# One layer on eight cores: the cumulative sum in single passes, two weight units in places of their own, the last norm in another order

## The chip, the cores and the metric

The kernel runs on one Trainium2 chip, on 8 cores at once. No core talks to another: each computes 64 of the 512 tokens of the result, and recomputes what it needs of the others. The metric is the time of one execution in device microseconds, taken on the slowest core; the median of three runs of the kernel before is 637.8 us (637.25 to 638.26).

On each core five engines run their own instruction streams: TensorE (PE; its weight loads are listed as PEld), VectorE (DVE), ScalarE (ACT), GpSimd (POOL) and SyncE (SP), which only issues transfers here. They are tied together by semaphores that the program sets and waits for. An engine takes its instructions in order, so what stands behind a waiting one waits too.

## The reference

One encoder layer in float32, with x of 512 tokens by 1024 channels:

```python
x = layer_norm(ALPHA * x + 0.5 * swiglu(x, ffn1_...), ln1_g, ln1_b)
x = layer_norm(ALPHA * x + hybrid_mixer(x, ...), ln2_g, ln2_b)
x = layer_norm(ALPHA * x + memory_cross_attention(x, mem, ...), ln3_g, ln3_b)
x = layer_norm(ALPHA * x + 0.5 * swiglu(x, ffn2_...), ln4_g, ln4_b)
```

A layer norm takes `(x - mean) * rsqrt(var + eps) * g + b` over the channels. In the mixer stand two attentions, gated and merged. One of them, the forgetting attention ("fox"), adds a decay to its scores:

```python
c = jnp.cumsum(jax.nn.log_sigmoid(f_logit), axis=1)      # over the 512 tokens, for each of 8 heads
s = q @ k.T * scale + c[query] - c[key]                  # then a causal softmax
```

## The kernel before

**Number format.** A matrix product in full float32 width is avoided almost everywhere. Instead an operand is split: ScalarE rounds it to its high part (`high`, line 1419, and `prep_to`, line 1579, for weights), VectorE subtracts that from the operand and so gets the low part (`low`, line 1829). TensorE multiplies the parts in single passes, high by high, high by low and low by high.

**Stages.** Up to about 350 us every core runs the first FFN for all tokens, each core with the tokens turned so that its own 64 come first. Then come the memory keys, the mixer, the memory attention and the second FFN, the latter two for the core's own 64 tokens alone. The change lies in this second part.

**The weight stream.** All weights from the mixer on come as one stream of 70 units of 1 MB each, numbered 0 to 69 in the order of their use (`STREAM`, line 118). SP issues them in order (line 670). Each unit goes to a place in on-chip memory (`slots`, line 139): a unit takes the place that has been free the longest, in a first-in, first-out list of 7 places to which a few more are added at certain units (`NEW_RAW`). Before SP issues a unit it waits until the unit that was in its place has been used by TensorE (`w_used`), or, for the first in a place, for whatever was in that memory before. Units 12 and 13 are the third gate tile, 14 is the second half of the fox values (`fox_v1`), 15 and 16 the fourth gate tile. Unit 22 is the first in place 7 and waits for the fox scores. When a unit has landed, ScalarE splits it half by half into `w_high`, VectorE makes `w_low` in place, and TensorE uses both. Six units are used unsplit.

**The cumulative sum.** The forget logits come out of a product for all tokens (lines 1133 and 1134: 16 passes of 512 columns). VectorE and ScalarE make the log gate `ls` of them, which the trace calls `forget_gate`, a tile of 128 partitions by 4 blocks of 8 heads (lines 2192 to 2199, 1645 to 1647). TensorE then multiplies it with `later`, a table of zeros and ones, in full float32 width: four products of 512 columns, one for each block of 128 tokens (line 1163). ScalarE takes the result into the decay rows (`decay_hi`). TensorE's order around it is: queries of the window attention (`swa_q`), cumulative sum, second half of the fox keys (`fox_keys(1)`), turning of the queries, fox queries.

**The end.** The second FFN's down projection uses units 59 to 69. Behind its last units come the residual sums in two halves of 512 channels, the statistics, and the norm (`own_layer_norm`, line 2299): each half is centred and multiplied by the gain (line 2317), then multiplied by the root that GpSimd makes of the variance (line 823) and given its bias (line 2324). SP stores each half when it is done (line 680). Gain and bias of this norm are loaded by SP behind the last unit of the stream (lines 676, 677).

## Time and profile before

| | us |
|---|---|
| median of three runs (lowest to highest) | 637.8 (637.25 to 638.26) |
| the profiled execution | 637.35 |
| its span, slowest core (7) | 635.5 |
| spans of the eight cores | 631.2 to 635.5 |
| busy on core 7: PE, PEld, DVE, ACT, POOL | 615.2, 531.0, 513.1, 371.9, 106.8 |

The span runs from the first instruction of a core to its last; the time of an execution is a little longer. "Busy" is the sum of the durations of an engine's instructions. TensorE's ends are modelled and neighbouring instructions overlap, so that a row with a length of 0.39 us can be followed by the next after 0.23 us: the distance between starts is what one costs. The PEclk of a stretch is the clock that TensorE was granted, where 1.00 is 2.4 GHz and 0.50 is 1.2 GHz. A DMA share is the mean busy share of the core's 16 DMA engines. In rows of single instructions the number at the start is the time since the start of the span; a bracket at the end gives the idle time of the engine just ahead of the row, and what ended it.

### The profile page before, as it was taken

The numbers are of one execution on the slowest core, as the hardware profiler recorded it, in microseconds if no ns is written. First come the engines' busy times: TensorE is split into PE (matmuls) and PEld (weight loads), VectorE is DVE, ScalarE is ACT, GpSimd is POOL, SyncE is SP. The second block draws the span as 40 slices with busy tenths as digits, with TensorE's granted clock in tenths as the row PEclk, the third lists the DMA queues.
The fourth block names the chain that finished last, engine by engine and source line by source line (L and its number), as shares of the span: only waits on it lengthen the run. The fifth ranks groups of instructions, "written<-read, shape, count | busy, mean of one in ns | idle before, by whom it ended". The sixth has DMA issues, their size and how long they took to land.

```text
span 635.5 us, 9457 instructions; the slowest of 8 cores (631.2 to 635.5 us)
## 1 busy us (share of the span) xinstructions
PE 615.2 (97%) x3684; PEld 531.0 (84%) x3684; DVE 513.1 (81%) x612; ACT 371.9 (59%) x507; POOL 106.8 (17%) x92
## 2 busy tenths in 40 slices
PE   6999999999999999999999999999999999999994
PEld 5888999999999999999988997688677668677863
DVE  3586998699789979978886975756679988898887
ACT  3545655455455444654554664777587467788871
POOL 0040240433154042306100400000000000000000
PEclk9999999999999999999999999999999999999998
DMA  8859956895797499459956784556999999999980
GB/s 249 261 129 322 199 132 169 261 226 141 247 193 199 92 328 212 122 142 300 197 190 233 224 284 185 198 199 205 333 277 319 345 332 333 349 344 345 339 281 18
DMA packets 34299, 150.23 MB, mean 236 GB/s; under 512 B 3888, under 2 KB 3888, under 8 KB 24784
## 3 DMA queue, kind: packets, MB, share of 16 engines
q1 hardware_dynamic: 24848, 120.47, 55.8%
q0 software_dynamic: 9408, 29.17, 22.2%
q8 instruction: 29, 0.48, 0.3%
q14 instruction: 14, 0.11, 0.1%
HBM read 127.34 MB, written 2.36 MB: 204 GB/s over the span
## 4 chain that ended last, share of the span: by engine, by line
PE 79%; issue 14%; DVE 3%; DMA 2%; ACT 1%; POOL 0%; POOLq 0%; SPq 0%; DVEq 0%; ACTq 0%
PE bank L924 29%; PE bank L850 9%; PE bank L843 9%; PE bank L844 9%; PE bank L845 9%; PE bank L1072 3%; PE bank L1073 3%; DMA raw<-in_ffn_plain 2%; PE bank L1068 1%; PE bank L869 1%; DVE w_low L1830 1%; PE bank L1312 1%; PE bank L1163 1%; PE bank L1331 1%; PE bank L1227 1%
## 5 line engine op out<-in xcount | busy, mean ns | idle before, releaser
L1830 DVE TENSOR_TENSOR w_low<-w_raw,w_high 128x1024 fp32r<-128x1024 f32 x128 | 148.2, 1218 | 25.2 <-ACT w_high L1579 25.0
L1579 ACT ACTIVATE w_high<-w_raw 128x1024 fp32r<-128x1024 f32 x128 | 125.5, 1049 | 2.5 <-DMA w_raw<-in_stream 2.4
L1830 DVE TENSOR_TENSOR ring_lo<-raw,ring_hi 128x1024 fp32r<-128x1024 f32 x60 | 84.1, 1404 | 31.4 <-ACT ring_hi L1417 31.2
L1417 ACT ACTIVATE ring_hi<-raw 128x1024 fp32r<-128x1024 f32 x60 | 63.3, 1058 | 49.2 <-DMA raw<-in_ffn_groups 19.6
L924 PE MATMUL bank<-xT_hi,ring_lo 128*128 128x256 f32 x288 | 81.5, 283 | 0.0
L924 PE MATMUL bank<-xT_lo,ring_hi 128*128 128x256 f32 x288 | 81.5, 283 | 0.0
L924 PE MATMUL bank<-xT_hi,ring_hi 128*128 128x256 f32 x288 | 81.4, 283 | 0.0
L924 PE MATMUL bank<-x_s,ring_hi 128*128 128x256 f32 x432 | 78.4, 283 | 0.0
L924 PEld LDWEIGHTS bank<-x_s,ring_hi 128*128 128x128 f32 x432 | 68.3, 192 | 1.1
L924 PE MATMUL bank<-x_s,ring_lo 128*128 128x256 f32 x216 | 61.1, 283 | 0.0
L1072 PE MATMUL bank<-w_high,x_pair 128*128 128x512 f32 (+1 forms) x148 | 57.8, 394 | 0.1
L924 PEld LDWEIGHTS bank<-xT_lo,ring_hi 128*128 128x128 f32 x288 | 55.3, 192 | 0.4
L924 PEld LDWEIGHTS bank<-xT_hi,ring_hi 128*128 128x128 f32 x288 | 55.3, 192 | 0.4
L1073 PE MATMUL bank<-w_low,x_pair 128*128 128x512 f32 (+1 forms) x148 | 55.6, 380 | 0.0
L924 PEld LDWEIGHTS bank<-xT_hi,ring_lo 128*128 128x128 f32 x288 | 55.3, 192 | 0.0
L1417 ACT ACTIVATE ring_hi<-wd 128x1024 fp32r<-128x1024 f32 x28 | 29.6, 1056 | 26.1 <-PE bank L924 10.6
L1981 DVE TENSOR_TENSOR xa<-xa,bank 128x512 f32<-128x512 f32 x66 | 42.1, 679 | 0.0
L924 PEld LDWEIGHTS bank<-x_s,ring_lo 128*128 128x128 f32 x216 | 41.4, 192 | 0.0
L1830 DVE TENSOR_TENSOR ring_lo<-wd,ring_hi 128x1024 fp32r<-128x1024 f32 x28 | 34.2, 1221 | 5.4 <-ACT ring_hi L1417 5.4
L1459 ACT ACTIVATE corner<-bank 128x512 f32<-128x512 f32 x27 | 16.1, 597 | 38.3 <-PE bank L924 38.3
L1072 PEld LDWEIGHTS bank<-w_high,x_pair 128*128 128x128 f32 x148 | 27.9, 188 | 7.7 <-issue 1.4
L1073 PEld LDWEIGHTS bank<-w_low,x_pair 128*128 128x128 f32 x148 | 27.9, 188 | 4.9 <-issue 0.2
(317 smaller groups left out, 1424.5 us busy)
## 6 DMA issues: line engine op xcount, KB each, us to landing
w_raw<-in_stream SPq DMA_DIRECT2D x70, 1024.0 KB, 12.9
raw<-in_ffn_groups SPq DMA_DIRECT2D x36, 512.0 KB, 6.6
wd<-in_ffn_w_down SPq DMA_DIRECT2D x10, 1024.0 KB, 8.5
t<-in_ffn_w_down SPq DMA_DIRECT2D x10, 512.0 KB, 10.2
raw<-raw POOLq DMA_DIRECT2D x9, 512.0 KB, 5.0
raw<-gate_t POOLq DMA_DIRECT2D x9, 512.0 KB, 7.0
raw<-in_ffn_plain SPq DMA_DIRECT2D x8, 512.0 KB, 8.2
t<-wd POOLq DMA_DIRECT2D x5, 512.0 KB, 9.5
```

The source lines that it names most:

```text
L843: pe.matmul(dst, hi, mhi, start=start, stop=False)
L844: pe.matmul(dst, hi, mlo, start=False, stop=False)
L845: return pe.matmul(dst, lo, mhi, start=False, stop=stop)
L850: mm = pe.matmul(dst, a, b, start=False, stop=True, skip_group_check=True)
L924: mm = pe.matmul(dst, a[:, k, cols], b[:, k, :], start=fresh, stop=True, skip_group_check=True)
L1072: pe.matmul(dst, act_pair, hi[:, j, cols], start=start, stop=False)
L1073: return pe.matmul(dst, act_pair, lo[:, j, cols], start=False, stop=stop)
L1417: nc.scalar.activation(dst, src, copy).then_inc(unit_hi, 1)
L1459: nc.scalar.activation((corner_0, corner_1, corner_2)[i][:, :], bank(g % 2), copy).then_inc(snap, 1)
L1579: nc.scalar.activation(w_highs[HIGH_SLOT[u]][:, cols], w_raw[W_SLOT[u]][:, cols], copy).then_inc(w_hi, 1)
L1830: nc.vector.tensor_tensor(dst, src, hi.bitcast(F32), ALU.subtract).then_inc(done, 1)
L1981: nc.vector.tensor_tensor(dst, dst, product_bank(q, bb), ALU.subtract if q in (4, 5) else ALU.add)\
```

## The change

Four things are changed.

1. The cumulative sum's left operand is split: ScalarE makes `ls_hi`, VectorE `ls_lo`, and `later` is declared as an operand of single passes. TensorE multiplies both parts with it, eight single passes in place of four products of full width.
2. Units 13 and 14 get places of their own, 13 and 14, in memory that is free for a while (`z_p`, `z_q`). These places are used once and don't enter the list. Unit 13 waits until the turned queries and the decay rows have been read, unit 14 until the cumulative sum is done. For the completion of these two loads, semaphores of the first FFN are used further.
3. SP loads gain and bias of the last norm when the last unit has landed, no longer right behind its issue.
4. In the last norm both halves are centred first, then both are normalised.

```diff
@@ -132,22 +132,24 @@
 AHEAD_NORM, AHEAD_GATE, AHEAD_HIGH, AHEAD_LOW, AHEAD_UP = 5, 2, 2, 3, 4
 
 
-EARLY_RAW, NEW_RAW = 7, {22: (7,), 24: (9,), 28: (10, 8), 43: (11,), 45: (12,)}
+EARLY_RAW, NEW_RAW = 7, {13: (13,), 14: (14,), 22: (7,), 24: (9,), 28: (10, 8), 43: (11,), 45: (12,)}
+USED_ONCE = (13, 14)
 EARLY_HIGH, NEW_HIGH = 4, {U["mem_q"] + 1: (4, 5)}
 
 
-def slots(units, early, new):
+def slots(units, early, new, used_once=()):
 
     where, before, last, oldest_first = {}, {}, {}, list(range(early))
     for u in units:
         oldest_first = list(new.get(u, ())) + oldest_first
         at = oldest_first.pop(0)
-        oldest_first.append(at)
+        if at not in used_once:
+            oldest_first.append(at)
         where[u], before[u], last[at] = at, last.get(at), u
     return where, before
 
 
-W_SLOT, W_BEFORE = slots(range(W_UNITS), EARLY_RAW, NEW_RAW)
+W_SLOT, W_BEFORE = slots(range(W_UNITS), EARLY_RAW, NEW_RAW, USED_ONCE)
 HIGH_SLOT, HIGH_BEFORE = slots(SPLIT_UNITS, EARLY_HIGH, NEW_HIGH)
 W_COUNT = {u: 16 * sum(W_SLOT[m] == W_SLOT[u] for m in range(u + 1)) for u in range(W_UNITS)}
 RAW_SLOTS = max(W_SLOT.values()) + 1
@@ -244,6 +246,8 @@
 
 
 RAW_SLOT, RAW_COUNT, RAW_BEFORE = raw_tables()
+for _i, _at in enumerate(USED_ONCE):
+    W_COUNT[_at] += max(RAW_COUNT[_key] for _key in RAW_SLOT if RAW_SLOT[_key] == 4 + _i)
 
 
 def program(nc, t, out):
@@ -330,7 +334,8 @@
         eps = place("eps", [P, 1], F32)
 
 
-        raw_places = (z_r, z_r + 8192, z_r + 16384, z_raw, z_v, z_lo, z_lo + 8192, z_a + 4096, z_p, z_h, z_xl + 8192, z_km, z_xh)
+        raw_places = (z_r, z_r + 8192, z_r + 16384, z_raw, z_v, z_lo, z_lo + 8192, z_a + 4096, z_p, z_h, z_xl + 8192, z_km, z_xh,
+                      z_p, z_q)
         w_raw = [place(f"w_raw{i}", [P, UNIT], F32, at)
                  for i, at in enumerate(raw_places)]
         w_lows = [place(f"w_low{i}", [P, UNIT], F32R, at) for i, at in enumerate(raw_places)]
@@ -362,7 +367,7 @@
         prob_sT = place("prob_sT", [P, PAIRS, P], F32, z_k + 2048)
         prob_f = place("prob_f", [P, PAIRS, SEQ], F32, z_xl + 8192)
         prob_fT = place("prob_fT", [P, 2, TB, P], F32, z_q)
-        later = place("later", [P, TB, SEQ], F32, z_q)
+        later = place("later", [P, TB, SEQ], F32R, z_q)
         gates = place("gates", [CHUNK, 2 * D], F32, z_xl)
         merged = place("merged", [CHUNK, D], F32, z_q + 4096)
         vm = place("vm", [P, MB, D], F32, z_xh)
@@ -397,6 +402,8 @@
         assert z <= z_h + 8192
         fz, fa, fl, ls = (place(f"forget_{name}", [P, TB, FOX_HEADS], F32, z_k + 2048 + 4 * TB * FOX_HEADS * i)
                           for i, name in enumerate(("z", "abs", "log", "gate")))
+        ls_hi, ls_lo = (place(f"ls_{name}", [P, TB, FOX_HEADS], F32R, z_k + 2048 + 4 * TB * FOX_HEADS * i)
+                        for i, name in ((4, "hi"), (5, "lo")))
         top_s, ntop_s, sum_s, esink, inv_s = (place(f"{name}_s", [P, PAIRS], F32) for name in ("top", "ntop", "sum", "esink", "inv"))
         top_f, ntop_f, sum_f, inv_f = (place(f"{name}_f", [P, PAIRS], F32) for name in ("top", "ntop", "sum", "inv"))
         top_m, ntop_m, sum_m, inv_m = (place(f"{name}_m", [CHUNK, MEM_HEADS], F32) for name in ("top", "ntop", "sum", "inv"))
@@ -431,7 +438,7 @@
         memT_spilled, memT_back = sem("memT_spilled"), sem("memT_back")
 
 
-        w_landed = [sem(f"w_landed{i}") for i in range(RAW_SLOTS)]
+        w_landed = [sem(f"w_landed{i}") for i in range(USED_ONCE[0])] + landed[4:6]
         w_hi, w_lo, w_used = sem("w_hi"), sem("w_lo"), sem("w_used")
         rows_lo_out, tile_out = sem("rows_lo_out"), sem("tile_out")
         bias_rows_in, bias_rows_low, decay_hi_out, decay_lo_made = (sem(n) for n in ("bias_rows_in", "bias_rows_low", "decay_hi_out",
@@ -663,6 +670,11 @@
                     sp.wait_ge(w_used, used_count(U["gates3"] + 1))
                 elif W_SLOT[u] == 10:
                     sp.wait_ge(f_probT, PAIRS)
+                elif W_SLOT[u] == 13:
+                    sp.wait_ge(swa_turned, 1)
+                    sp.wait_ge(decay_out, 2)
+                elif W_SLOT[u] == 14:
+                    sp.wait_ge(f_products, 3)
                 elif W_SLOT[u] == 11:
                     sp.wait_ge(m_scores, 2)
                 else:
@@ -672,7 +684,7 @@
                     sp.dma_start(gate_rows[P - R_LOW:P, 0, :], t["bias_rows"][P - R_LOW:P, :]).then_inc(tables_in, 16)
                     for name in TABLES[1:]:
                         sp.dma_start(tables[name][:, :, :], t[name]).then_inc(tables_in, 16)
-            sp.wait_ge(own_norm, 4)
+            sp.wait_ge(w_landed[W_SLOT[W_UNITS - 1]], W_COUNT[W_UNITS - 1])
             sp.dma_start(gain[:, :], t["ln4_g"].to_broadcast([CHUNK, D])).then_inc(last_gains, 16)
             sp.dma_start(bias[:, :], t["ln4_b"].to_broadcast([CHUNK, D])).then_inc(last_gains, 16)
             for half in range(2):
@@ -1157,10 +1169,11 @@
             own_tile(T_SWA_Q, U["swa_q"], x_pair)
 
 
-            pe.wait_ge(ls_made, 1)
+            pe.wait_ge(ls_made, 3)
             pe.wait_ge(later_in, 16)
             for b in range(TB):
-                mm = pe.matmul(bank(4)[0:FOX_HEADS, :], ls[:, b, :], later[:, b, :], start=b == 0, stop=b == TB - 1)
+                pe.matmul(bank(4)[0:FOX_HEADS, :], ls_hi[:, b, :], later[:, b, :], start=b == 0, stop=False)
+                mm = pe.matmul(bank(4)[0:FOX_HEADS, :], ls_lo[:, b, :], later[:, b, :], start=False, stop=b == TB - 1)
             mm.then_inc(f_products, 1)
 
             fox_keys(1, (2, 5))
@@ -1645,6 +1658,8 @@
             nc.scalar.activation(fl[:, :, :], fa[:, :, :], ACT.Exp, scale=-1.0).then_inc(f_log, 1)
             act.wait_ge(f_log, 1)
             nc.scalar.activation(fl[:, :, :], fl[:, :, :], ACT.Ln, bias=1.0).then_inc(f_log, 1)
+            act.wait_ge(ls_made, 1)
+            high(ls_hi[:, :, :], ls[:, :, :], ls_made)
             low_rows(T_SWA_Q, U["swa_q"] + 1)
             prep_to(U["fox_q"])
             fox_keys_out(0)
@@ -2198,6 +2213,8 @@
             dve.wait_ge(f_log, 2)
             nc.vector.scalar_tensor_tensor(out=ls[:, :, :], in0=fz[:, :, :], scalar=0.0, in1=fl[:, :, :], op0=ALU.min,
                                            op1=ALU.subtract).then_inc(ls_made, 1)
+            dve.wait_ge(ls_made, 2)
+            low(ls_lo[:, :, :], ls[:, :, :], ls_hi[:, :, :], ls_made)
             add_rows(T_SWA_Q, own_q[0:CHUNK, 0, :])
             split_to(U["fox_q"])
             dve.wait_ge(decay_hi_out, 1)
@@ -2305,12 +2322,17 @@
                     dve.wait_ge(own_gains, 32 * (n + 1))
                 else:
                     dve.wait_ge(last_gains, 32)
-                for half in range(2):
-                    centred_half(n, half)
-                    normal_half(n, half)
                 if n < 2:
                     for half in range(2):
+                        centred_half(n, half)
+                        normal_half(n, half)
+                    for half in range(2):
                         x_low_half(n, half)
+                else:
+                    for half in range(2):
+                        centred_half(n, half)
+                    for half in range(2):
+                        normal_half(n, half)
 
             def centred_half(n, half):
                 dst = columns_half(x_own, half)
```

How the instructions move is seen at three places. The first is ScalarE around the log gate; `forget_log` is the logarithm, `rows_lo` the low rows of the window queries, `w_high` the splitting of the fox queries' first unit. Before:

```order
L1645 ACT_TABLE_LOAD
L1645 ACTIVATE forget_log<-forget_abs 128x32 [waits f_abs]
L1647 ACT_TABLE_LOAD
L1647 ACTIVATE forget_log<-forget_log 128x32 [waits f_log]
L1615 ACTIVATE rows_lo<-bank 64x512 [waits w_used]
L1579 ACTIVATE w_high_128<-w_raw_106 128x1024 [waits w_used,w_landed5]
L1579 ACTIVATE w_high_128<-w_raw_106 128x1024 [waits w_used]
```

After:

```order
L1658 ACT_TABLE_LOAD
L1658 ACTIVATE forget_log<-forget_abs 128x32 [waits f_abs]
L1660 ACT_TABLE_LOAD
L1660 ACTIVATE forget_log<-forget_log 128x32 [waits f_log]
L1433 ACTIVATE ls_hi<-forget_gate 128x32 [waits ls_made]
L1628 ACTIVATE rows_lo<-bank 64x512 [waits w_used]
L1592 ACTIVATE w_high_132<-w_raw_106 128x1024 [waits w_used,w_landed5]
L1592 ACTIVATE w_high_132<-w_raw_106 128x1024 [waits w_used]
```

One operation has come in, which waits for VectorE (`ls_made`), ahead of the copy that waits for TensorE.

The second place is SP's stream from unit 11 to unit 18, one row for each. `w_raw_101` is place 0, `w_raw_107` place 6, `w_raw_114` and `w_raw_115` are the new places 13 and 14. Before:

```order
L670 DMA w_raw_105<-in_stream 128x2048 [waits w_used]
L670 DMA w_raw_106<-in_stream 128x2048 [waits w_used]
L670 DMA w_raw_107<-in_stream 128x2048 [waits w_used]
L670 DMA w_raw_101<-in_stream 128x2048 [waits w_used]
L670 DMA w_raw_102<-in_stream 128x2048 [waits w_used]
L670 DMA w_raw_103<-in_stream 128x2048 [waits w_used]
L670 DMA w_raw_104<-in_stream 128x2048 [waits w_used]
L670 DMA w_raw_105<-in_stream 128x2048 [waits w_used]
```

After:

```order
L682 DMA w_raw_105<-in_stream 128x2048 [waits w_used]
L682 DMA w_raw_106<-in_stream 128x2048 [waits w_used]
L682 DMA w_raw_114<-in_stream 128x2048 [waits decay_out,swa_turned]
L682 DMA w_raw_115<-in_stream 128x2048 [waits f_products]
L682 DMA w_raw_107<-in_stream 128x2048 [waits w_used]
L682 DMA w_raw_101<-in_stream 128x2048 [waits w_used]
L682 DMA w_raw_102<-in_stream 128x2048 [waits w_used]
L682 DMA w_raw_103<-in_stream 128x2048 [waits w_used]
```

Units 13 and 14 (third and fourth row) wait for other things than a used place, and the places 6, 0, 1, ... come two units later in the row, so that each of them is asked for by a unit that is two further on.

The third place is VectorE at the last norm, from the statistics on; `mv` holds mean and variance, `veps` goes to GpSimd. Before:

```order
L2295 BN_STATS stats<-xa 64x6 [waits tile_out]
L2301 BN_AGGR mv<-stats 64x2 [waits dve_step]
L2303 TENSOR_SCALAR veps<-mv 64x1 [waits own_mean]
L2317 SCALAR_TENSOR_TENSOR xa<-xa,mv,gain 64x512 [waits last_gains]
L2324 SCALAR_TENSOR_TENSOR xa<-xa,rstd_own,bias 64x512 [waits own_centred,own_rstd]
L2317 SCALAR_TENSOR_TENSOR xa<-xa,mv,gain 64x512
L2324 SCALAR_TENSOR_TENSOR xa<-xa,rstd_own,bias 64x512 [waits own_centred,own_rstd]
```

After:

```order
L2312 BN_STATS stats<-xa 64x6 [waits tile_out]
L2318 BN_AGGR mv<-stats 64x2 [waits dve_step]
L2320 TENSOR_SCALAR veps<-mv 64x1 [waits own_mean]
L2339 SCALAR_TENSOR_TENSOR xa<-xa,mv,gain 64x512 [waits last_gains]
L2339 SCALAR_TENSOR_TENSOR xa<-xa,mv,gain 64x512
L2346 SCALAR_TENSOR_TENSOR xa<-xa,rstd_own,bias 64x512 [waits own_centred,own_rstd] x2
```

The second centring has moved ahead of the first normalising; the centrings wait for the gain only, the normalisings for the root.

## Rows read from the trace of the kernel before

**Rows 1.** Spans of the cores, each with its mean granted TensorE clock:

```profile
core 7: 635.5 us, clock 0.994
```

**Rows 2.** Busy us by stretch: length, PE PEld DVE ACT POOL, clock, DMA share, GB/s.

```profile
428.00:433.00 5.00, 5.00 (x30) 4.29 (x28) 2.38 (x3) 0.92 (x2) 0.00 (x0) 1.00 0.00 0
...
464.00:600.00 136.00, 133.15 (x678) 103.38 (x677) 120.23 (x146) 102.20 (x146) 3.09 (x4) 1.00 0.99 336
```

**Rows 3.** Waits of TensorE between 400 and 628 us: total, times, longest.

```profile
PE bank L1096 <- DVE xa L2324: 1.2, 2, 1.0
...
PE bank L843 <- DVE w_low L1830: 0.3, 1, 0.3
```

**Rows 4.** ScalarE in order of time: start, length, engine, line, operation, idle before.

```profile
449.22 2.01 ACT L1579 ACTIVATE w_high<-w_raw 128x1024 fp32r<-128x1024 f32 x2 [1.09 <-DMA w_raw<-in_stream]
...
456.30 2.07 ACT L1420 ACTIVATE vf<-bank 128x512 f32<-128x512 f32 x4 [5.07 <-PE bank L845]
```

**Rows 5.** The same view of VectorE and ScalarE, around the last unit.

```profile
612.62 11.44 DVE L1830 TENSOR_TENSOR w_low<-w_raw,w_high 128x1024 fp32r<-128x1024 f32 x10
...
619.46 2.01 ACT L1579 ACTIVATE w_high<-w_raw 128x1024 fp32r<-128x1024 f32 x2 [1.30 <-DMA w_raw<-in_stream]
```

**Rows 6.** All engines around the cumulative sum, in order of time.

```profile
399.29 0.23 ACT L1647 ACTIVATE forget_log<-forget_log 128x32 f32<-128x32 f32 x1
...
399.55 0.19 DVE L2199 SCALAR_TENSOR_TENSOR forget_gate<-forget_z,forget_log 128x32 f32<-128x32 f32 x1 [0.97 <-ACT forget_log L1647]
...
400.71 3.60 PE L1163 MATMUL bank<-later,forget_gate 128*8 128x512 f32 x8
...
400.81 0.59 ACT L1615 ACTIVATE rows_lo<-bank 64x512 f32<-64x512 f32 x1 [1.29 <-PE bank L1073]
...
404.24 0.50 PE L843 MATMUL bank<-xT_hi,w_high 128*128 128x512 f32 x1
```

**Rows 7.** One line of the forget projection: length min/median/max ns, first and last start.

```profile
L1133 PE MATMUL bank<-xT_hi,wf_pair x8: 388/392/397, 389.2 to 392.4; 128*16 128x512 f32 x8
```

**Rows 8.** VectorE and TensorE between 408 and 416 us, in order of time.

```profile
408.80 4.62 DVE L1830 TENSOR_TENSOR w_low<-w_raw,w_high 128x1024 fp32r<-128x1024 f32 x4
...
415.45 0.46 PE L1096 MATMUL bank<-ident,q_turned 64*128 64x64 f32 x4
```

**Rows 9.** SP's stream loads 14 and 22, in order of time.

```profile
431.86 0.33 SPq L670 DMA_DIRECT2D w_raw<-in_stream  x1
...
461.66 0.33 SPq L670 DMA_DIRECT2D w_raw<-in_stream  x1
```

**Rows 10.** VectorE and TensorE around 445 us, in order of time.

```profile
443.81 4.61 DVE L1830 TENSOR_TENSOR w_low<-w_raw,w_high 128x1024 fp32r<-128x1024 f32 x4
...
445.07 0.50 PE L843 MATMUL bank<-w_high,xT_hi 128*128 128x512 f32 x1 [0.27 <-DVE w_low L1830]
```

**Rows 11.** All engines in the last norm, in order of time.

```profile
629.42 0.73 DVE L2317 SCALAR_TENSOR_TENSOR xa<-xa,mv,gain 64x512 f32<-64x512 f32 x1
...
629.58 0.98 POOL L823 TENSOR_TENSOR rstd_own<-veps,expo 64x1 f32<-64x1 f32 x1 [84.83 <-DVE veps L2303]
...
630.60 0.74 DVE L2324 SCALAR_TENSOR_TENSOR xa<-xa,rstd_own,bias 64x512 f32<-64x512 f32 x1 [0.44 <-POOL rstd_own L823]
...
631.26 0.73 DVE L2317 SCALAR_TENSOR_TENSOR xa<-xa,mv,gain 64x512 f32<-64x512 f32 x1
...
632.10 0.74 DVE L2324 SCALAR_TENSOR_TENSOR xa<-xa,rstd_own,bias 64x512 f32<-64x512 f32 x1
```

**Rows 12.** VectorE and GpSimd in the first norm, in order of time.

```profile
356.36 1.28 DVE L1857 SCALAR_TENSOR_TENSOR xa<-xa,rstd,ln_b 128x1024 f32<-128x1024 f32 x1
...
356.73 1.33 POOL L773 TENSOR_TENSOR rstd<-var,expo 128x1 f32<-128x1 f32 x1 [3.43 <-ACT var L1589]
...
357.62 1.23 DVE L1830 TENSOR_TENSOR ring_lo<-wd,ring_hi 128x1024 fp32r<-128x1024 f32 x1
```

**Rows 13.** DMA issues: number, KB each, median us from issue to landing.

```profile
bias<-in_ln_b SPq DMA_DIRECT2D x1, 256.0 KB, 23.4
```

## The prediction

> **What bounds the kernel now.** I read the spans of the cores first. All eight do the same work and core 7 is the slowest with 635.5 us [rows 1]; the profiled execution took 637.35 us, so 1.85 us lie around the span. The median of the three timed runs is 637.8 us, 0.45 us above the profiled one. The sum below is made against 637.35 us and carried over to 637.8 us.
>
> Next, busy time by stretches of the second half [rows 2]. TensorE is busy in nearly all of it (133.15 of 136 us between 464 and 600, at a granted clock of 1.00, the upper of its two levels, 2.4 GHz). The DMA engines are empty in 428 to 433 and full (0.99) from 464 to 600. So either TensorE with the chains between the engines sets the end, or the weight stream. Which one is read from the waits. Of what TensorE waits for between 400 and 628 us there are six rows, from 1.2 down to 0.3 us, 3.9 us together [rows 3]; none names a transfer. ScalarE, which takes every landed unit first, waits for a transfer twice: 1.09 us ahead of 449.22 [rows 4] and 1.30 us ahead of 619.46 [rows 5]. The first is harmless: ScalarE then sits idle for 5.07 us, until 456.30 [rows 4]. The second is the last unit of all, and there VectorE is the one that is late: it works through ten halves without a gap from 612.62 to 624.06 [rows 5]. The ninth begins about 621.8 by my count (612.62 + 8 x 1.144), while ScalarE has the half it reads ready about 620.5. So the stream has some 1.3 us in hand at the very end, and TensorE and VectorE bind it. **An amount taken out of TensorE's work at 400 us therefore reaches the end if all that TensorE needs later is released by TensorE itself, or has slack.**
>
> **The cumulative sum.** It now takes eight instructions of 512 columns, two to each product of full width: the group starts at 400.71 and the next product at 404.24, 3.53 us [rows 6]. The new form has eight single passes. Their price is read from sixteen such passes with a narrow stationary side, the forget projection: one line starts its eight from 389.2 to 392.4, with the other line's eight in between, so 14 steps in 3.2 us or 0.23 us each [rows 7]. Eight are 1.84 us; the saving is **1.69 us**. Bounds: at the 0.39 us that the row lists as one pass's length (start to end, while the next overlaps) eight are 3.12 us and the saving 0.41; below nothing, if each pass cost what one full-width product costs now (3.53 / 4 = 0.88), eight are 7.06 us, a loss of 3.53. I take 0.23, since it is the same operand type, the same 512 columns and nearly the same stationary width.
>
> Two operations are added ahead of it, a high part on ScalarE and a low part on VectorE, each with a wait, and TensorE waits for the last. The log gate is made at 399.55 to 399.74. An operation of this shape takes ScalarE 0.23 us (the logarithm just before) and VectorE 0.19 us (the log gate itself) [rows 6]; with 0.05 us of hand-over at each step, about what lies between 399.52 and 399.55, the low part is ready at about 400.3. TensorE comes at 400.71. So 0.4 us of cover is left and the cost is zero; without the cover it is 0.6 us, the two operations with their hand-overs. No function table should be loaded for the copy: the one at 400.81 follows the same logarithm today without. Queued behind the new ScalarE operation is just that copy, which waits for TensorE until 400.81 [rows 6], and behind the new VectorE operation the sum that waits for the copy: both start as before.
>
> What does TensorE need next that does not move with it? The query rotation, which ends before 408.80, and the four halves of the query and value weights that VectorE makes from 408.80 to 413.42. TensorE would come for the turned queries at 415.45 - 1.69 = 413.8, and for those weights after that [rows 8]: covered by 5 us and by at least 0.3. From there on ScalarE and VectorE wait for TensorE, and so does the stream: the first unit of its long full stretch is issued at 461.66 [rows 9], when TensorE has made the scores, and would be issued 1.69 us sooner.
>
> **Units 13 and 14.** They get places of their own, and each unit from 15 to 21 takes the place that was its second predecessor's, so the stream runs two units further ahead. Today 14 is issued only at 431.86, when unit 7 is used [rows 9]; the empty DMA engines of 428 to 433 are the price [rows 2]. In the new order 14 follows 13 at once, at about 417. Does anyone wait for 14? TensorE has a gap of 0.27 us at 445.07, in front of the products that read it. But VectorE only comes to that unit in the group that starts at 443.81, with no idle time ahead of it [rows 10]. So the gap is the splitting engine's, not the landing's. I count **0**; at most the 0.27 us go too. It cannot cost by crowding: the four loads from 12 to 15 would have the DMA engines to themselves up to 433, before ScalarE comes to 12. Unit 22 still waits for the scores, so the two units of advance are gone by then: the DMA engines will be empty before 460 us instead of at 428.
>
> **Last norm weights loaded last.** The two loads, 0.5 MB, are issued right behind the last unit; at 336 GB/s [rows 2] they take 1.6 us of the engines while its last pieces come in. Moved behind its landing they give it up to 1.6 us. ScalarE waits 1.30 us for it, VectorE's unbroken run leaves nothing of that to the end [rows 5]: **0**, at most the 1.30 us. The cost is a new wait on SP, with the output stores queued behind it. The loads would be issued at about 617.7 (619.4 less 1.69), and are wanted when VectorE centres, at 629.42 less 1.69, or 627.7.
>
> **Both halves centred first.** Today the end is: centre 629.42, GpSimd's root 629.58 to 630.56, normalise 630.60, centre 631.26, normalise 632.10 to 632.84, store [rows 11]. Two such operations that do not depend on each other stand 0.66 us apart (630.60, 631.26), a dependent one 0.84 (631.26, 632.10). In the new order: centre 629.42, centre 630.08, normalise 630.74 (the root is there at 630.56), normalise 631.40 to 632.14. That saves **0.70 us** on the second store, which ends the run. Bounds: 0.74 if the second normalising followed the root with nothing lost (630.60 + 0.66 + 0.84 = 632.10), 0.17 by rival A.
>
> GpSimd's root is weighed here, since it now runs beside two centrings. There are four such roots in the first norm, beside VectorE operations that read two tiles; one stands here [rows 12]. It was issued at 356.73 beside an operation that ran to 357.64, and ended at 358.06, 0.42 us later, although another such operation had been started at 357.62. The other three end 0.41 to 0.43 us after the operation that was running, too. So GpSimd is let in between. The Trainium skill's page SBUF — State Buffer, section "Who interferes with whom", says that a VectorE instruction with two SBUF inputs and a GpSimd instruction that reads SBUF exclude each other, whichever was issued first keeping the port for its whole length. For the operation that was running the trace agrees [rows 12]; if the second centring counted as first too, the root would end at about 631.2, which is rival A.
>
> **Sum.** 1.69 + 0.70 = 2.39 us: 637.35 becomes 634.96, and 637.8 becomes **635.4 us**.
>
> **Rivals.**
> A. The second centring keeps GpSimd out as well. The root then ends 0.41 us after about 630.81, at 631.22; normalising begins at 631.27 and ends 0.66 + 0.74 later, at 632.67. The norm saves 0.17 us: 635.9. For it: both centrings read two tiles. Against it: that root and the three like it [rows 12].
> B. The 1.69 us are swallowed before the end by something that does not move with TensorE. Only the 0.70 us stay: 637.1. For it: little cover at 413.8, and a stream that is full from 464 on. Against it: the stream's start moves too, its end loses 1.6 us of other loads, and it has 1.3 us in hand.
> C. In runs slower than the profiled one the last unit lands so late that the stream does bind the end. Then moving the norm weights counts as well, by up to some 1.2 us: about 634.2. For it: the 0.45 us between the profiled run and the median, and the 1.30 us wait [rows 5]. Against it: VectorE's unbroken run.
> D. Slower: the norm weights come too late, now that they are sent for only at about 617.7. VectorE waits for them at 627.7 and each microsecond beyond is paid in full. The change turns from gain to loss where they land after 627.7 + 2.4 = 630.1, some 12 us after being issued. The same load takes 23.4 us today, in a full queue [rows 13]; at 23.4 it would land at 641.1 and the run would take about 13 us longer than forecast, 648. Against it: by then no unit is left to load.
> E. The sum does not run in single passes, and each costs 0.88 us: 637.8 + 3.53 - 0.70 = 640.6. Against it: the sixteen passes [rows 7].
>
> **How the numbers follow.** Forecast 0.72, A 0.07, B 0.08, C 0.08, D 0.02, E 0.03. The likeliest case's own range is 634.8 to 636.1 (the timed runs of one kernel spread over 1 us). With A, most of C and part of B in it the range is 634.2 to 636.7. A measurement of this kernel can tell about 0.2%, 1.3 us, from no change, so faster means below 636.5: forecast, A and C, less a little for noise, 0.86. Same is B and that noise, 0.10; slower is D and E, 0.04 with the rest of the noise in the middle.
>
> **What would show it.** The group of the cumulative sum takes 1.8 to 1.9 us and begins within 0.1 us of the end of the product ahead of it. Unit 14 is issued at about 417, unit 22 about 1.7 us sooner, and the gap before the products that read 14 stays at about 0.3 us. ScalarE's wait for the last unit is gone; VectorE's ten halves still run without a gap and begin about 1.7 us sooner. The last store is issued about 2.4 us sooner, with two centrings 0.66 us apart and no wait for the root. Wrong would be: a root that ends past 1.2 us (A), a wait of TensorE that grows (B), a wait of VectorE for the norm weights (D), eight passes at over 0.3 us (E).

## The result and the profile after

The changed kernel takes **634.4 us** (median of 8 runs) against 637.8 for the one before: ratio 0.9948, 95% interval 0.993 to 0.9967. It is 3.4 us faster; 2.4 were forecast (635.4 us, range 634.2 to 636.7). Two of the 8 runs after and one of the 8 before ran at a lower clock; such runs, and such cores of a trace, are left out of the ratios and of all that is counted below, though not of these two medians.

The profiled execution took 633.88 us; its slowest core, 3, has a span of 632.1. Spans first, as in [rows 1]:

```profile
core 3: 632.1 us, clock 0.997
core 4: 629.0 us, clock 0.996
```

The fastest and the slowest core differ by 3.1 us although they do the same work. Where that comes from is seen in the view of one line, the forget projection, on core 4 and then on core 3 (length min/median/max in ns, first and last start):

```profile
L1145 PE MATMUL bank<-xT_hi,wf_pair x8: 388/392/397, 385.0 to 388.2; 128*16 128x512 f32 x8
```

```profile
L1145 PE MATMUL bank<-xT_hi,wf_pair x8: 388/392/397, 388.1 to 391.3; 128*16 128x512 f32 x8
```

All of the difference is there before the change begins to act. So the traces are compared by two **distances** that do not contain the first part: A, from the start of the first pass of the forget projection to the start of VectorE's first residual sum of the last half; B, from that sum to the issue of the second store. On the eight cores A is 235.83 to 235.97 us after the change (median 235.88), and was 237.73 to 238.12 (237.77) before: **1.89 us less**. B is 5.19 on all eight, and was 5.89: **0.70 less**. Together 2.59 us.

Core 3 around the cumulative sum, all engines in order of time, answering [rows 6]:

```profile
398.16 0.23 ACT L1660 ACTIVATE forget_log<-forget_log 128x32 f32<-128x32 f32 x1
...
398.42 0.19 DVE L2214 SCALAR_TENSOR_TENSOR forget_gate<-forget_z,forget_log 128x32 f32<-128x32 f32 x1 [0.97 <-ACT forget_log L1660]
...
398.64 0.23 ACT L1433 ACTIVATE ls_hi<-forget_gate 128x32 fp32r<-128x32 f32 x1 [0.26 <-DVE forget_gate L2214]
...
398.91 0.19 DVE L1845 TENSOR_TENSOR ls_lo<-forget_gate,ls_hi 128x32 fp32r<-128x32 f32 x1 [0.29 <-ACT ls_hi L1433]
...
399.25 0.39 PE L1085 MATMUL bank<-w_low,x_pair 128*128 128x512 f32 x1
399.48 0.39 PE L1175 MATMUL bank<-later,ls_hi 128*8 128x512 f32 x1
...
401.09 0.40 PE L1176 MATMUL bank<-later,ls_lo 128*8 128x512 f32 x1
...
401.33 0.39 PE L855 MATMUL bank<-xT_hi,w_high 128*128 128x512 f32 x1
```

The group takes 401.33 - 399.48 = 1.85 us where it took 3.53, and the low part is ready at 399.10, 0.38 us before TensorE comes. The end of the same core, answering [rows 5] and [rows 11]:

```profile
607.47 9.57 ACT L1592 ACTIVATE w_high<-w_raw 128x1024 fp32r<-128x1024 f32 x10
...
609.61 11.44 DVE L1845 TENSOR_TENSOR w_low<-w_raw,w_high 128x1024 fp32r<-128x1024 f32 x10
...
623.97 0.66 DVE L2307 SCALAR_TENSOR_TENSOR xa<-xa,bank 64x512 f32<-64x512 f32 x1
...
626.41 1.40 DVE L2339 SCALAR_TENSOR_TENSOR xa<-xa,mv,gain 64x512 f32<-64x512 f32 x2
626.57 0.99 POOL L835 TENSOR_TENSOR rstd_own<-veps,expo 64x1 f32<-64x1 f32 x1 [84.82 <-DVE veps L2320]
627.73 1.40 DVE L2346 SCALAR_TENSOR_TENSOR xa<-xa,rstd_own,bias 64x512 f32<-64x512 f32 x2
628.50 1.15 SPq L692 DMA_DIRECT2D out<-xa  x2
```

ScalarE splits its ten last halves in one row, so the wait for the last unit, 1.30 us in [rows 5], is gone; VectorE's ten are without a gap, as before. The two centrings stand in one row, and the root takes 0.99 us under them, as it did (0.98). Gain and bias are now there 4.3 us after their issue, where they took 23.4 in [rows 13] (DMA issues of this core, median us to landing last):

```profile
bias<-in_ln_b SPq DMA_DIRECT2D x1, 256.0 KB, 4.3
```

Last the stream, answering [rows 9]: units 13 and 14 leave in one row at 415.41, unit 22 at 458.62.

```profile
415.41 0.83 SPq L682 DMA_DIRECT2D w_raw<-in_stream  x2
...
458.62 0.33 SPq L682 DMA_DIRECT2D w_raw<-in_stream  x1
```

From the forget projection on that is 27.7 us for unit 14 instead of 42.6, and 70.5 instead of 72.4 for unit 22.

### The profile page after: what moved, and what is told of

Same layout as the page of the kernel before. It is cut to its first block, busy times and chain, and to the rows that moved or that the text cites. A ratio compares the mean times of both kernels' runs of the same rounds, so it can differ in the third digit from the quotient of the medians.

```text
span 632.1 us, 9460 instructions; the slowest of 8 cores (629.0 to 632.1 us)
## 1 busy us (share of the span) xinstructions
PE 612.8 (97%) x3684; PEld 530.3 (84%) x3684; DVE 509.8 (81%) x613; ACT 371.6 (59%) x508; POOL 104.9 (17%) x92
## 4 chain that ended last, share of the span: by engine, by line
PE 91%; DVE 4%; DMA 1%; ACT 1%; issue 1%; POOL 0%; DVEq 0%; SPq 0%; ACTq 0%
PE bank L936 29%; PE bank L862 10%; PE bank L855 9%; PE bank L856 9%; PE bank L857 9%; PE bank L1084 8%; PE bank L1085 7%; PE bank L1080 3%; PE bank L1114 2%; DMA raw<-in_ffn_plain 1%; PE bank L881 1%; DVE w_low L1845 1%; PE bank L1325 1%; PE bank L1344 1%; PE bank L1240 1%
## 5 line engine op out<-in xcount | busy, mean ns | idle before, releaser
L1845 DVE TENSOR_TENSOR w_low<-w_raw,w_high 128x1024 fp32r<-128x1024 f32 x128 | 148.2, 1217 | 23.4 <-ACT w_high L1592 23.3
L1845 DVE TENSOR_TENSOR ring_lo<-raw,ring_hi 128x1024 fp32r<-128x1024 f32 x60 | 82.1, 1371 | 32.0 <-ACT ring_hi L1430 31.8
L1430 ACT ACTIVATE ring_hi<-wd 128x1024 fp32r<-128x1024 f32 x28 | 29.6, 1056 | 21.0 <-PE bank L936 9.4
```

What stands on the lines that cost most here:

```text
L1430: nc.scalar.activation(dst, src, copy).then_inc(unit_hi, 1)
L1845: nc.vector.tensor_tensor(dst, src, hi.bitcast(F32), ALU.subtract).then_inc(done, 1)
```

## The experiments

The theory: TensorE's saved time at 400 us reaches the end whole, the norm's order gives 0.70 us, and units 13 and 14 and the late norm weights give nothing on most cores. The rivals are that the stream swallows a part, or that one of the two edits priced at zero carries a part of the 3.4 us. First the four edits, each alone in the kernel before. Each diff is the core of that part of the whole diff.

**The cumulative sum alone.**

```diff
-                mm = pe.matmul(bank(4)[0:FOX_HEADS, :], ls[:, b, :], later[:, b, :], ...)
+                pe.matmul(bank(4)[0:FOX_HEADS, :], ls_hi[:, b, :], later[:, b, :], ...)
+                mm = pe.matmul(bank(4)[0:FOX_HEADS, :], ls_lo[:, b, :], later[:, b, :], ...)
```

> The kernel before with the cumulative sum in eight single passes as the only edit. Theory (TensorE's time at 400 us reaches the end whole, because all that comes later is released by TensorE or has slack): from the first pass of the forget projection to the last residual sum every core takes 1.8 to 1.9 us less than before (237.8 us becomes 235.9), the median goes from about 637.7 to 635.9, ratio 0.997. The last norm is as before (5.89 us from the last residual sum to the second store). ScalarE still waits about 1.3 us for the last unit, and the stream gives nothing back. Rival (the gain is swallowed by the stream unless units 13 and 14 are sent early): under 0.7 us less, above 637.0. Rival (the changed kernel's 3.4 us are mostly this edit, beyond what the passes save): 3 us less, 634.7.

Measured: A is 235.85 to 235.97 on six cores, 236.28 and 237.47 on the other two; B 5.89. Ratio 0.9983 (0.9957 to 1.0009). The interval is too wide to tell the forecast 0.997 from no change, so the distances decide. On six cores the whole of the 1.89 us comes from this edit and needs no other. On the other two the rival's case occurs in part: the stream takes back 0.4 and 1.6 us. ScalarE and VectorE of the longer one, core 3, show how (start, length, ..., idle before):

```profile
615.72 2.01 ACT L1582 ACTIVATE w_high<-w_raw 128x1024 fp32r<-128x1024 f32 x2 [3.46 <-DMA w_raw<-in_stream]
...
616.81 4.82 DVE L1835 TENSOR_TENSOR w_low<-w_raw,w_high 128x1024 fp32r<-128x1024 f32 x4 [1.30 <-ACT w_high L1582]
```

Here the last unit but one is 3.46 us late for ScalarE, VectorE waits 1.30 us, and A is 1.57 us longer. This core is the slowest of that execution.

**The last norm alone.**

```diff
-                for half in range(2):
-                    centred_half(n, half)
-                    normal_half(n, half)
+                    for half in range(2):
+                        centred_half(n, half)
+                    for half in range(2):
+                        normal_half(n, half)
```

> The kernel before with the last norm's two centrings first as the only edit. Theory: GpSimd's root still takes 0.98 to 1.01 us with two centrings behind each other, the second store is issued 5.19 us behind the last residual sum instead of 5.89, the first 0.14 later; everything ahead of it is as before, so 0.70 us less: about 637.0, ratio 0.999. Rival (the second centring keeps GpSimd out): the root takes over 1.5 us and only 0.17 us are saved, 637.5.

Measured: B is 5.19 on all eight cores, the first store 4.52 instead of 4.38. A is as before on six cores, and on two 0.3 and 0.7 longer, where VectorE waits for a late last unit. Core 0, in order of time:

```profile
625.58 1.39 DVE L2322 SCALAR_TENSOR_TENSOR xa<-xa,mv,gain 64x512 f32<-64x512 f32 x2
625.73 0.99 POOL L823 TENSOR_TENSOR rstd_own<-veps,expo 64x1 f32<-64x1 f32 x1 [84.82 <-DVE veps L2303]
626.90 1.40 DVE L2329 SCALAR_TENSOR_TENSOR xa<-xa,rstd_own,bias 64x512 f32<-64x512 f32 x2
```

The root ends at 626.72 while the second centring, by the row's 1.39 us, still runs until 626.97; it is not kept out. The time (ratio 1.0019, 0.9973 to 1.0064) can't resolve the 0.1% that this edit is worth.

**Units 13 and 14 alone.**

```diff
-EARLY_RAW, NEW_RAW = 7, {22: (7,), 24: (9,), 28: (10, 8), 43: (11,), 45: (12,)}
+EARLY_RAW, NEW_RAW = 7, {13: (13,), 14: (14,), 22: (7,), 24: (9,), 28: (10, 8), 43: (11,), 45: (12,)}
+USED_ONCE = (13, 14)
```

> The kernel before with units 13 and 14 in places of their own as the only edit. Theory: unit 14 is issued about 12 us sooner and units 15 to 21 as well, and nobody was waiting for them: from the forget projection to the last residual sum 237.8 us as before, to 0.1 us; the median within 0.4 us of before, 637.7. The gap of 0.27 us ahead of the products that read unit 14 stays, since VectorE's splitting makes it. Rival (some of the later gaps hang on the landings): up to 0.3 us less in that distance. Rival (part of the 3.4 us that the whole change gave comes from here): 0.8 us less, 636.9.

Measured: unit 14 leaves 13 us sooner (29.6 instead of 42.6 us after the forget projection), unit 22 at 72.42 as before. A is 237.72 to 237.79 on five of the six cores counted; the sixth has 239.40 by late last units, which this edit doesn't touch. Ratio 1.0007 (0.9983 to 1.0031). The gap ahead of the products of unit 14 has not moved (TensorE of core 3):

```profile
440.89 0.50 PE L853 MATMUL bank<-w_high,xT_hi 128*128 128x512 f32 x1 [0.27 <-DVE w_low L1840]
```

So nobody had waited for these units, and the gap is VectorE's. The one longer core can't be laid to this edit, since late last units lengthen single cores of the kernel before in the same way (below).

**The norm weights last, alone.**

```diff
-            sp.wait_ge(own_norm, 4)
+            sp.wait_ge(w_landed[W_SLOT[W_UNITS - 1]], W_COUNT[W_UNITS - 1])
```

> The kernel before with gain and bias of the last norm sent for only when the last unit has landed, as the only edit. Theory: ScalarE's wait of 1.3 us for the last unit falls to zero or close to it and VectorE's ten halves run unbroken as before, so the distance from the forget projection to the last residual sum stays at 237.8 us and the median at 637.7, to 0.4 us. Rival (on the slower cores the last unit binds the end): the distance shrinks by up to 1.2 us on them, median 636.5 to 637. Rival (the norm weights come late): VectorE waits for them ahead of the first centring, and the run is longer by that wait.

Measured: A is 237.69 to 237.79 on all eight cores, ratio 1.0011 (0.9988 to 1.0035). ScalarE and VectorE of core 0:

```profile
607.25 9.57 ACT L1579 ACTIVATE w_high<-w_raw 128x1024 fp32r<-128x1024 f32 x10
...
609.39 11.43 DVE L1830 TENSOR_TENSOR w_low<-w_raw,w_high 128x1024 fp32r<-128x1024 f32 x10
```

ScalarE's wait is gone and VectorE's row is as long as in [rows 5]: what is taken from the one isn't the other's to give.

**That edit taken back, the other three left.** The same lines as in the diff above, the other way round, in the changed kernel.

> The changed kernel with gain and bias of the last norm sent right behind the last unit again; the other three edits stay. Theory (the edit is worth nothing on most cores, but some cores' last units land late enough to make VectorE wait, as on 7 of the 32 cores of the four traces without it and on none of the 32 with it): most cores at 235.9 us from the forget projection to the last residual sum, with ScalarE waiting 0 to 2.5 us for the last unit; one to three cores in eight with a wait over 2.5 us and a distance 0.2 to 1.7 us longer. Median 0 to 0.8 us above the changed kernel's. Rival (nothing hangs on it): eight cores at 235.9 to 0.1. Rival (the single passes make the stream bind the end everywhere): all eight cores over 236.3.

Measured: seven cores with A at 235.84 to 235.89, the eighth at 236.40; ratio to the kernel before 0.9938 (0.9918 to 0.9959), so no loss that the time shows. The eighth core, ScalarE and VectorE:

```profile
616.58 2.01 ACT L1592 ACTIVATE w_high<-w_raw 128x1024 fp32r<-128x1024 f32 x2 [2.95 <-DMA w_raw<-in_stream]
...
617.67 2.36 DVE L1845 TENSOR_TENSOR w_low<-w_raw,w_high 128x1024 fp32r<-128x1024 f32 x2 [0.42 <-ACT w_high L1592]
```

Over all traces but the two with extra loads (next): without the edit VectorE waits for a late last unit on 7 of 38 cores, and A is 0.3 to 1.6 us longer there; with it on none of 44. The edit does what rival C said, but on single cores, and neither of the two timed comparisons shows it.

**How much the stream has in hand.** Two loads of 512 KB more ahead of the last unit, in the kernel before and in the changed one:

```diff
+                if u == W_UNITS - 1:
+                    for i, spare in enumerate(spares):
+                        sp.dma_start(spare[:, :], t["stream"][u][:, D * i:D * (i + 1)]).then_inc(tables_in, 16)
                 sp.dma_start(w_raw[W_SLOT[u]][:, :], t["stream"][u]).then_inc(w_landed[W_SLOT[u]], 16)
```

> The kernel before with two extra loads of 512 KB sent on the stream's queue ahead of the last unit. Theory (the stream has 1.3 us in hand at the end): at 336 GB/s 1 MB is 3.1 us, so ScalarE waits about 4.4 us for the last unit instead of 1.3, and the last residual sum comes 1.8 us later (239.6 us from the forget projection instead of 237.8). Rival (the stream binds the end already): 3.1 us later. Rival (it has far more in hand than 1.3 us): under 0.5 us later.

> The changed kernel with the same two extra loads ahead of the last unit. Theory: its last unit lands 1.4 us ahead of ScalarE, and VectorE has another 1.3 us in hand behind ScalarE, so 3.1 us of extra loads make ScalarE wait about 1.7 us and move the last residual sum by 0.3 to 0.6 us (236.3 instead of 235.9). Rival (the change took the stream's reserve away): 1.8 us later or more, as in the kernel before. Rival (the reserve is larger still): no difference.

Measured, before: ScalarE waits 2.5 to 6.8 us for the last unit, core by core (median 5.1, expected 4.4), and A is 0.1 to 6.2 us longer (median 3.8, expected 1.8), so on most cores more than even the rival's 3.1. Changed: the waits are 1.0 to 3.0 us, and A is as before on six cores, 0.44 and 1.5 us longer on two (expected 0.3 to 0.6). Core 3 of the changed kernel, ScalarE and VectorE:

```profile
615.55 2.01 ACT L1597 ACTIVATE w_high<-w_raw 128x1024 fp32r<-128x1024 f32 x2 [2.90 <-DMA w_raw<-in_stream]
...
616.65 2.36 DVE L1850 TENSOR_TENSOR w_low<-w_raw,w_high 128x1024 fp32r<-128x1024 f32 x2 [0.36 <-ACT w_high L1597]
```

2.90 less 0.36 is 2.54; a wait of 2.52 left no gap on VectorE, one of 2.83 left 0.30, one of 2.95 left 0.42. So ScalarE may wait 2.53 us for the last unit before anybody else notices; where the unit before it is late as well, it is less (core 3 of the sum alone: a wait of 3.46 for that one left 1.30, so 2.16). The kernel before used up 1.30 of it on its slowest core, and had 1.23 in hand; the forecast said 1.3. But on core 1 of the same trace it had nothing in hand, and A was 0.35 us longer there than on the median core:

```profile
617.60 2.01 ACT L1579 ACTIVATE w_high<-w_raw 128x1024 fp32r<-128x1024 f32 x2 [2.77 <-DMA w_raw<-in_stream]
...
618.69 2.36 DVE L1830 TENSOR_TENSOR w_low<-w_raw,w_high 128x1024 fp32r<-128x1024 f32 x2 [0.25 <-ACT w_high L1579]
```

The prediction had read core 7 alone. In the first trace of the changed kernel the longest such wait near the end is 0.33 us (core 6). The price beyond the 2.53 us was set too low. Core 0 of the kernel before with the extra loads, ScalarE, VectorE and TensorE:

```profile
620.92 2.00 ACT L1584 ACTIVATE w_high<-w_raw 128x1024 fp32r<-128x1024 f32 x2 [6.75 <-DMA w_raw<-in_stream]
...
622.01 2.36 DVE L1835 TENSOR_TENSOR w_low<-w_raw,w_high 128x1024 fp32r<-128x1024 f32 x2 [4.21 <-ACT w_high L1584]
...
623.38 0.77 PE L1077 MATMUL bank<-w_high,h_pair 128*128 128x512 f32 x1 [3.75 <-DVE w_low L1835]
...
625.50 0.63 PE L1077 MATMUL bank<-w_high,h_pair 128*128 128x512 f32 x1
625.93 0.63 PE L1078 MATMUL bank<-w_low,h_pair 128*128 128x512 f32 x1
```

The stretch by busy time (columns as in [rows 2]):

```profile
620.00:630.00 10.00, 5.69 (x12) 3.64 (x12) 5.27 (x7) 3.19 (x4) 0.00 (x0) 0.66 0.02 6
```

VectorE waits 4.21 us, and A is 6.0 longer. The rest goes with TensorE's granted clock, which had been 1.00 up to its wait of 3.75 us and is 0.66 on the mean of these 10 us: its passes stand 0.43 us apart (625.50, 625.93) in place of 0.23. On the two cores where VectorE waited only 0.93 and 1.02 us, the clock was 1.00 in these last products and A rose by 0.98 and 1.05; where it waited 2.3 to 4.3 us, A rose by 3.7 to 6.2.

**Where the 0.2 us beyond the passes come from.** 3.53 - 1.85 is 1.68, and A fell by 1.89. In the changed kernel the first block goes at full width again:

```diff
+                if b == 0:
+                    pe.matmul(bank(4)[0:FOX_HEADS, :], ls[:, b, :], later[:, b, :].bitcast(F32), start=True, stop=False)
+                    continue
```

> The changed kernel with the first of the four blocks of the cumulative sum as one product of full width again, the other three in single passes. It tells where the 0.20 us come from that the edit saved beyond 3.53 - 1.85 = 1.68 us: in the kernel before the group began 0.10 us behind the place it has now, and the first pass behind it took 0.10 us longer. Theory (each change between the two forms costs 0.10 us, in either direction): full-width block 0.88, six passes 1.39, and 0.10 at each of its two ends, 2.47 us in place of 1.85; the distance from the forget projection to the last residual sum goes from 235.87 to 236.49. Rival (the 0.20 us hang on the length or the end of the full-width group, not on the change of form): 2.27 in place of 1.85, 236.29. Rival (a single full-width product costs more than a quarter of the group): over 236.7.

Measured: A is 236.44 to 236.53, 0.64 more than the changed kernel's; expected by the theory 0.62, by the rival 0.42. TensorE of core 3:

```profile
398.05 0.39 PE L1085 MATMUL bank<-w_low,x_pair 128*128 128x512 f32 x1
398.37 1.03 PE L1176 MATMUL bank<-later,forget_gate 128*8 128x512 f32 x2
...
399.33 0.40 PE L1178 MATMUL bank<-later,ls_hi 128*8 128x512 f32 x1
399.56 0.39 PE L1179 MATMUL bank<-later,ls_lo 128*8 128x512 f32 x1
```

The full-width product comes 0.32 us after the pass ahead of it, a single pass comes 0.23 after it: 0.09 for the change of form. And it takes 0.96 until the next, where four in a row took 3.53 / 4 = 0.88 each. In the kernel before, the second change shows behind the group (TensorE of its core 3):

```profile
402.07 0.50 PE L843 MATMUL bank<-xT_hi,w_high 128*128 128x512 f32 x1
402.41 0.40 PE L844 MATMUL bank<-xT_lo,w_high 128*128 128x512 f32 x1
```

0.34 us lie between these two, where the next ones stand 0.23 apart. Each change of form costs about 0.1 us, and the edit took two of them away: from the last pass ahead of the group to the second one behind it 0.32 + 3.53 + 0.34 became 0.23 + 1.85 + 0.23, 1.88 us less. That it is the form that costs isn't shown. In [rows 10] the pass at 445.07 follows an idle gap, with no full-width product ahead of it, and the next one comes 0.34 us later too:

```profile
445.41 0.39 PE L844 MATMUL bank<-w_low,xT_hi 128*128 128x512 f32 x1
```

So the 0.1 us behind the group may belong to the start of any run of passes; no run tells these apart.

**The cover of the added operations.** In the changed kernel, eight copies ahead of the high part:

```diff
+            act.wait_ge(f_log, 2)
+            for i in range(8):
+                nc.scalar.activation(pad[:, i, :, :], fl[:, :, :], ACT.Copy)
             act.wait_ge(ls_made, 1)
             high(ls_hi[:, :, :], ls[:, :, :], ls_made)
```

> The changed kernel with eight extra ScalarE copies of 128x32 ahead of the high part of the log gate. Theory: the low part is ready 0.38 us ahead of TensorE's coming, so a delay of the low part by d moves the cumulative sum, and with it the end, by d - 0.38 and no more; eight copies at 0.15 to 0.23 us each, less the 0.27 us that ScalarE waits there today, make d 0.9 to 1.6, and the distance from the forget projection to the last residual sum 236.4 to 237.1 instead of 235.9. Rival (later work has slack that takes the delay up): 235.9. Rival (no cover, the two added operations cost from the start): the whole of d.

Measured: A is 236.19 to 236.34, 0.38 more. Core 3, all engines:

```profile
397.47 1.06 ACT L1664 ACTIVATE pad<-forget_log 128x32 f32<-128x32 f32 x8
...
398.69 0.19 DVE L1849 TENSOR_TENSOR ls_lo<-forget_gate,ls_hi 128x32 fp32r<-128x32 f32 x1 [1.03 <-ACT ls_hi L1434]
...
398.93 0.39 PE L1176 MATMUL bank<-later,ls_hi 128*8 128x512 f32 x1 [0.24 <-DVE ls_lo L1849]
```

The copies are quicker than I had taken them, 0.13 us each, so the low part is later by 0.73 us only (1.67 instead of 0.94 from the logarithm's start to the low part's end). Less the cover of 0.38 that is 0.35, and with 0.05 of hand-over the 0.40 by which the group starts later; it reaches the end undiminished. Neither rival (0 or the whole 0.73) fits.

**The other norms the same way.** The changed kernel with both halves centred first in the two norms in mid-program too:

```diff
+                for half in range(2):
+                    centred_half(n, half)
+                for half in range(2):
+                    normal_half(n, half)
                 if n < 2:
                     for half in range(2):
-                        centred_half(n, half)
-                        normal_half(n, half)
-                    for half in range(2):
                         x_low_half(n, half)
```

> The changed kernel with the two earlier norms of a core's own rows (behind the mixer and behind the memory attention) also centred in both halves first. Theory: in each the second half is normalised 0.70 us sooner and the first 0.14 later, and TensorE waits for the second half's turning: in the changed kernel 1.02 us in the second of them; in the first, the 0.5 us by which the turned half comes behind the memory products ends up in the start of the next products. From the forget projection to the last residual sum 1.1 to 1.3 us less than the changed kernel's 235.9, so 634.7; median 1.2 us below the changed kernel's of the same call, ratio to it 0.998. Rival (TensorE's next products are bound by VectorE's splitting, which is queued behind both norms): nothing, 235.9. Rival (the first half, 0.14 later, is what TensorE waits for): 0.3 us more.

> The changed kernel once more, on the chip of the other runs of this call. Theory: 235.9 us from the forget projection to the last residual sum and 5.19 from there to the second store on every core; what differs between cores and runs lies ahead of the forget projection, up to about 4 us from core to core. Ratio to the kernel before 0.996 (2.6 us less), to 0.003. Rival (more than the 2.6 us belongs to the change): 0.9948 again, with a shorter stretch ahead of the forget projection on all cores.

Measured for the changed kernel: A 235.84 to 235.89 and B 5.19 on all eight cores, as in its first trace, and a ratio of 0.9944 (0.9912 to 0.9976), which holds the theory's 0.996 and the rival's 0.9948 alike. The first part is not shorter than before, against the rival: the forget projection begins at 385.1 to 389.3 us (median of the cores 386.7) where it began at 384.8 to 389.2 (385.7). With the other norms: A 235.10 to 235.18 on the four cores counted, 0.72 less; expected were 1.1 to 1.3. Core 3 in the norm behind the memory attention:

```profile
538.25 1.40 DVE L2335 SCALAR_TENSOR_TENSOR xa<-xa,mv,gain 64x512 f32<-64x512 f32 x2
...
539.57 1.40 DVE L2342 SCALAR_TENSOR_TENSOR xa<-xa,rstd_own,bias 64x512 f32<-64x512 f32 x2
...
541.03 0.46 PE L1108 MATMUL bank<-ident,xa 64*128 64x64 f32 x4 [0.20 <-DVE xa L2342]
```

In the changed kernel that turning waits longer:

```profile
544.09 0.46 PE L1108 MATMUL bank<-ident,xa 64*128 64x64 f32 x4 [1.02 <-DVE xa L2346]
```

TensorE's wait falls from 1.02 to 0.20 us there, and all of the 0.72 us is this norm's. The norm behind the mixer gave nothing. There the turning of the first half stands behind TensorE's own memory products, and the next products need the low part of the first half, so the order of the second doesn't count; my expectation had read that wrongly. By its ratio to the kernel before (0.9955, 0.9928 to 0.9983) it can't be told from the changed kernel; by A on each core it is the fastest of all.

**What the times say by cores.** Medians over the runs of the median core's span and of the slowest core's, in us, each beside the kernel before on the same chip:

| kernel (runs) | median core | before | slowest core | before |
|---|---|---|---|---|
| changed, second time (3) | 630.65 | 632.83 (10) | 632.30 | 635.85 |
| other norms too (4) | 629.67 | 632.83 (10) | 632.75 | 635.85 |
| norm weights taken back (6) | 630.33 | 632.77 (8) | 632.15 | 635.25 |
| sum alone (9) | 630.50 | 632.85 (22) | 633.10 | 634.30 |
| norm alone (6) | 632.27 | 632.85 (22) | 635.55 | 634.30 |
| units alone (7) | 632.90 | 632.85 (22) | 635.00 | 634.30 |
| weights alone (10) | 632.55 | 632.85 (22) | 635.10 | 634.30 |

The median core is 2.2 to 2.4 us faster with all of the change or all but the norm weights, near the 2.59 of the distances; such medians are off by up to 0.5 us, as the rows of single edits show against their distances (sum 2.35 for 1.89, norm 0.58 for 0.70, weights 0.30 for 0). The metric takes the slowest core, which lies 1 to 3 us behind by the first part and by single late units, and differs from set to set of runs.

## Why the prediction was right, and where it missed

- **What bounds.** Right: A fell by all that TensorE saved, and the 0.40 us by which the group was made to start later came out at the end as 0.38. The slack of the stream was right on the core that was read (1.23 us, forecast 1.3), but not on every core.
- **Cumulative sum, 1.69 us.** The mechanism was right, the size was off: 1.89. The passes came at 0.23 us (eight in 1.85, forecast 1.84). What the step left out was the change between the two forms of product, about 0.1 us at each end of the group (whether the form or the new start of a run costs it is open). [rows 6] had a trace of it: the first product behind the group is listed with 0.50 us where its like have 0.39.
- **Added operations, 0.** Right: ready 0.38 us early, forecast 0.4, and a delay beyond that cover was paid in full. The two operations with their hand-overs took 0.49 us from the log gate's end (398.61 to 399.10), where 0.6 was given.
- **Units 13 and 14, 0.** Right; unit 14 left 27.7 us after the forget projection (forecast 417 on core 7, where [rows 7] has the projection at 389.2: 27.8), the gap stayed 0.27, and unit 22 moved with TensorE by 1.9.
- **Norm weights last, 0.** Right as far as the times tell, and for the slowest core of the profile: ScalarE lost its wait and VectorE's run was the same. What I had as a matter of slower runs (rival C) is one of single cores: where ScalarE's wait passes 2.53 us, the late unit does count. The landing was never at risk (4.3 us, rival D).
- **Both halves centred first, 0.70.** Right to the hundredth. The root is not held by the second centring (0.99 us), so rival A is out. The Trainium skill's page SBUF — State Buffer, "Who interferes with whom", has a VectorE instruction with two SBUF inputs and a GpSimd instruction that reads SBUF exclude each other; by [rows 12] that holds here for the one that is running, and by the norm's rows not for the next one in VectorE's queue.
- **Rivals B and E.** E is out by the eight passes at 0.23 us. B is out by A on every core of both traces of the changed kernel; with the sum alone it took 0.4 and 1.6 us on two cores of eight.
- **The sum.** 2.39 forecast, 2.59 by the distances, 3.4 by the medians. The 634.4 us lie 0.2 us inside the lower end of the range, which had been set there for rival C; that the time fell inside it is in part luck. Of the rest of 0.8, no trace shows a part that belongs to the change: the first part ends at the forget projection, which begins at 385.0 to 388.1 us on the cores after and at 384.8 to 389.2 before, the core that came last to it before was also the one with the longest span, and in the second trace of the changed kernel the last core came to it at 389.3. 2.59 us is a ratio of 0.9959, inside the interval, and the median core gives 2.2 to 2.4. So the 0.8 us lie among the slowest cores, and their cause stays open. Chance among them would do, but three sets of runs with at least the first, second and fourth edit gave 0.9948, 0.9944 and 0.9938, all below 0.9959, though each interval holds it; the four edits alone, on one other chip, all came out above their distances (0.9983 for 0.9970, 1.0019 for 0.9989, 1.0007 and 1.0011 for 1), and so did the kernel with the other norms too (0.9955 for 0.9948).

## What to carry to other kernels

Measure a change that is worth 0.3% by a distance within the trace that leaves out what the change doesn't touch, on every core: it resolved 0.1 us here, where eight runs resolved 1.2. Price an instruction that differs in form from its neighbours with the change of form on either side, by the distance from the last neighbour ahead to the second one behind. And a wait that goes away is worth what its follower's slack leaves of it: read from which length on the next engine waits, and beyond it expect more than microsecond for microsecond where TensorE's granted clock falls with it (here 0.93 and 1.02 us of waiting cost 0.98 and 1.05, and 4.21 cost 6.0).

## What had not been expected of the hardware

- A change between full-width products and single passes costs about 0.1 us in either direction (0.32 us to the first full-width product, 0.34 from the first single pass behind the group to the second one, 0.23 between passes of one form); 0.34 stands behind a pass that follows an idle gap, too.
- A late unit that kept VectorE waiting for 4.2 us cost 6.0: TensorE's granted clock, 1.00 ahead of its own wait of 3.75 us, was 0.66 on the mean of the 10 us around and behind it.
- The same 1 MB of extra loads made ScalarE wait 2.5 us on one core and 6.8 on another of the same execution, where without them the waits for it were 0 to 2.8; 1 MB at the 336 GB/s of [rows 2] is 3.1 us.
